# The last quarter of each feed-forward weight block kept whole and multiplied in fp32, without GpSimd

## What was changed

GpSimd's loop is gone. The last piece of each block is neither rounded nor split: the loads are the same, and TensorE multiplies the fp32 weights of that piece with the fp32 activations, one product in the place of three. So ScalarE rounds three pieces of a block, VectorE makes three differences of a block as before, and `hT_lo`, `fT_hi` and `fT_lo` cover three quarters of what they covered. In `up` the whole slices are k = 6 and 7; in `down` the whole slice (k = 3) comes first and waits for ScalarE's evacuation alone, and the wait for `fT_lo` comes behind it.

```diff
--- before.py
+++ after.py
@@ -49,6 +49,7 @@
 FB = 512
 NB = FF // FB
 FF_PIECES = 4
+FF_WHOLE = {"up": 1, "down": 1}
 SMALL = 4 * 16
 ROUND_MAGIC = 1.5 * 2.0 ** 23
 TWO_PI = (6.28125, 0.0019350051879882812, 3.01991598e-07)
@@ -382,10 +383,18 @@
         FF_ORDER = [("up", 0), ("up", 1)]
         for nb in range(NB):
             FF_ORDER += [("down", nb)] + [("up", nb + 2)] * (nb + 2 < NB)
+        DOWN_SPLIT, UP_SPLIT = FF_PIECES - FF_WHOLE["down"], 2 * (FF_PIECES - FF_WHOLE["up"])
         FF_SLOTS, FF_HIS = len(ff_at), len(ff_hi_at)
 
         G_PIECES = KD // 2
-        WH_BASE, WL_BASE, FLP_BASE = NZ + 1 + 2 * GATES * G_PIECES, NZ + 2 * GATES, 2 * GATES * (G_PIECES - 1)
+        WH_BASE, WL_BASE = NZ + 1 + 2 * GATES * G_PIECES, NZ + 2 * GATES
+
+        def ff_split(n):
+
+            return FF_PIECES - FF_WHOLE[FF_ORDER[n][0]]
+
+        def ff_split_before(n):
+            return sum(ff_split(m) for m in range(n))
 
         def store_l(eng, queue, c):
             eng.wait_ge(s_le, c + 1)
@@ -597,12 +606,6 @@
                     pool.wait_ge(s_ge, GATES // 2 + j + 1)
                     nc.gpsimd.tensor_tensor(y_mla[:, cols], y_mla[:, cols], gate_b[:, cols], ALU.mult).then_inc(s_bv, 1)
 
-                for n in range(2 * NB):
-                    pool.wait_ge(s_wh, WH_BASE + FF_PIECES * (n + 1))
-                    piece = FF_PIECES - 1
-                    nc.gpsimd.tensor_tensor(ff_lo[n % FF_SLOTS][:, piece], ff[n % FF_SLOTS][:, piece], ff_hi[n % FF_HIS][:, piece].bitcast(F32),
-                                            ALU.subtract).then_inc(s_flp, 1)
-
             @block.scalar
             def _(act):
                 act.wait_ge(s_vcol, 16)
@@ -883,7 +886,7 @@
                     if n >= FF_HIS:
                         kind, nb = FF_ORDER[n - FF_HIS]
                         act.wait_ge(s_fm if kind == "up" else s_dn, nb + 1)
-                    for piece in range(FF_PIECES):
+                    for piece in range(ff_split(n)):
                         nc.scalar.activation(ff_hi[n % FF_HIS][:, piece], ff[n % FF_SLOTS][:, piece], ACT.Copy).then_inc(s_wh, 1)
 
                 nc.scalar.activation(stat[:, 61:62], eps[:, 0:1], ACT.Sqrt)
@@ -922,7 +925,7 @@
                         act.wait_ge(s_dn, nb - 1)
                     src = ps[(7, 0)[nb % 2]].rearrange("p (k q) -> p k q", q=OWN)
                     nc.scalar.activation(fT[:, nb % 2], src, ACT.Square)
-                    nc.scalar.activation(fT_hi[:, nb % 2], src, ACT.Square).then_inc(s_fte, 1)
+                    nc.scalar.activation(fT_hi[:, nb % 2, 0:DOWN_SPLIT], src[:, 0:DOWN_SPLIT], ACT.Square).then_inc(s_fte, 1)
 
                 act.wait_ge(s_hm, 2)
                 round_ff(2)
@@ -1250,8 +1253,8 @@
 
                 def lo_ff(n):
 
-                    for piece in range(FF_PIECES - 1):
-                        dve.wait_ge(s_wh, WH_BASE + FF_PIECES * n + piece + 1)
+                    for piece in range(ff_split(n)):
+                        dve.wait_ge(s_wh, WH_BASE + ff_split_before(n) + piece + 1)
                         nc.vector.tensor_tensor(ff_lo[n % FF_SLOTS][:, piece], ff[n % FF_SLOTS][:, piece],
                                                 ff_hi[n % FF_HIS][:, piece].bitcast(F32), ALU.subtract).then_inc(s_wl, 1)
 
@@ -1275,14 +1278,15 @@
                     nc.vector.tensor_tensor(hT[:, 4 * j:4 * j + 4], ps[1 + j].rearrange("p (k q) -> p k q", q=OWN),
                                             gain.unsqueeze(2).to_broadcast([P, KD // 2, OWN]), ALU.mult).then_inc(s_hte, 1)
                 dve.wait_ge(s_hn, 2)
-                nc.vector.tensor_tensor(hT_lo[:], hT[:], hT_hi[:].bitcast(F32), ALU.subtract).then_inc(s_hte, 1)
+                nc.vector.tensor_tensor(hT_lo[:, 0:UP_SPLIT], hT[:, 0:UP_SPLIT], hT_hi[:, 0:UP_SPLIT].bitcast(F32), ALU.subtract).then_inc(s_hte, 1)
 
                 dve.wait_ge(s_root, ROOT["h"])
                 dch(dve, nc.vector.reciprocal(stat[:, 5:6], stat[:, 4:5]))
                 for nb in range(NB + 1):
                     if nb:
                         dve.wait_ge(s_fte, nb)
-                        nc.vector.tensor_tensor(fT_lo[:, (nb - 1) % 2], fT[:, (nb - 1) % 2], fT_hi[:, (nb - 1) % 2].bitcast(F32),
+                        nc.vector.tensor_tensor(fT_lo[:, (nb - 1) % 2, 0:DOWN_SPLIT], fT[:, (nb - 1) % 2, 0:DOWN_SPLIT],
+                                                fT_hi[:, (nb - 1) % 2, 0:DOWN_SPLIT].bitcast(F32),
                                                 ALU.subtract).then_inc(s_fr, 1)
                     if nb == 1:
                         lo_ff(3)
@@ -1790,9 +1794,8 @@
 
 
                 def block_at(n):
-                    pe.wait_ge(s_wl, WL_BASE + (FF_PIECES - 1) * (n + 1))
-                    pe.wait_ge(s_flp, FLP_BASE + n + 1)
-                    return ff_hi[n % FF_HIS], ff_lo[n % FF_SLOTS]
+                    pe.wait_ge(s_wl, WL_BASE + ff_split_before(n + 1))
+                    return ff_hi[n % FF_HIS], ff_lo[n % FF_SLOTS], ff[n % FF_SLOTS]
 
                 def transpose_f(nb):
                     pe.wait_ge(s_fr, 2 * nb + 1)
@@ -1804,7 +1807,7 @@
 
                 def up(n, nb):
 
-                    w_h, w_l = (w[:].rearrange("p j (k d) -> p (j k) d", d=FB) for w in block_at(n))
+                    w_h, w_l, w_whole = (w[:].rearrange("p j (k d) -> p (j k) d", d=FB) for w in block_at(n))
                     if nb >= 2:
                         pe.wait_ge(s_fr, 2 * nb - 3)
                     for k in range(KD):
@@ -1812,25 +1815,34 @@
                             if k == 2:
                                 transpose_h(1)
                             pe.wait_ge(s_hn, 1 + 2 * k // KD)
-                        for m, w in enumerate((w_h, w_l)):
-                            mm(ps[3 + nb % 2], hT_hi[:, k, :], w[:, k, :], start=(k == 0 and m == 0), stop=False)
+                        if k < UP_SPLIT:
+                            for m, w in enumerate((w_h, w_l)):
+                                mm(ps[3 + nb % 2], hT_hi[:, k, :], w[:, k, :], start=(k == 0 and m == 0), stop=False)
+                        else:
+                            mm(ps[3 + nb % 2], hT[:, k, :], w_whole[:, k, :], start=False, stop=False)
                         if nb and k == KD // 2:
                             transpose_f(nb - 1)
                     pe.wait_ge(s_hte, 3)
-                    for k in range(KD):
-                        ins = mm(ps[3 + nb % 2], hT_lo[:, k, :], w_h[:, k, :], start=False, stop=(k == KD - 1))
+                    for k in range(UP_SPLIT):
+                        ins = mm(ps[3 + nb % 2], hT_lo[:, k, :], w_h[:, k, :], start=False, stop=(k == UP_SPLIT - 1))
                     ins.then_inc(s_fm, 1)
 
                 def down(n, nb):
-                    w_h, w_l = (w[:] for w in block_at(n))
-                    pe.wait_ge(s_fr, 2 * nb + 2)
+                    w_h, w_l, w_whole = (w[:] for w in block_at(n))
+                    slices = (*range(DOWN_SPLIT, FB // P), *range(DOWN_SPLIT))
+                    pe.wait_ge(s_fte, nb + 1)
                     for step in range(2 * FB // P):
 
-                        g, k = (step // (FB // P), step % (FB // P)) if nb == NB - 1 else (step % 2, step // 2)
-                        columns_ = slice(g * HALF, (g + 1) * HALF)
-                        for m, (st, w) in enumerate(((fT_hi, w_h), (fT_hi, w_l), (fT_lo, w_h))):
-                            ins = mm(ps[5 + g], st[:, nb % 2, k, :], w[:, k, columns_], start=(nb == 0 and k == 0 and m == 0),
-                                     stop=(nb == NB - 1 and k == FB // P - 1 and m == 2))
+                        g, at = (step // (FB // P), step % (FB // P)) if nb == NB - 1 else (step % 2, step // 2)
+                        k, columns_ = slices[at], slice(g * HALF, (g + 1) * HALF)
+                        if k >= DOWN_SPLIT:
+                            parts = ((fT, w_whole),)
+                        else:
+                            parts = ((fT_hi, w_h), (fT_hi, w_l), (fT_lo, w_h))
+                            pe.wait_ge(s_fr, 2 * nb + 2)
+                        for m, (st, w) in enumerate(parts):
+                            ins = mm(ps[5 + g], st[:, nb % 2, k, :], w[:, k, columns_], start=(nb == 0 and at == 0 and m == 0),
+                                     stop=(nb == NB - 1 and at == FB // P - 1 and m == len(parts) - 1))
                         if nb == NB - 1 and step == FB // P - 1:
                             ins.then_inc(s_hm, 1)
                         if nb == NB - 2 and step == FB // P - 1:
```

## What the kernel has to compute

```python
    merged = jax.nn.sigmoid(gate_a) * y_a + jax.nn.sigmoid(gate_b) * y_b
    h = h + merged @ w_out[l]
    f = rms_norm(h, norm_ffn[l]) @ w_ff_up[l]
    h = h + jnp.square(jax.nn.relu(f)) @ w_ff_down[l]
return rms_norm(h, norm_final)
```

## Baseline

| what | value |
| --- | --- |
| median of 3 runs | 579.33 us (577.83 to 581.79) |
| profiled execution, slowest core | 574.7 us span (cores 566.3 to 574.7) |
| PE busy | 488.3 us (85%) |
| DVE busy | 353.6 us (62%) |
| ACT busy | 295.0 us (51%) |
| POOL (GpSimd) busy | 178.8 us (31%) |
| L603, `ff_lo` on POOL, 16 instructions | 45.0 us, 2810 ns each |
| L1255, `ff_lo` on DVE, 48 instructions | 74.9 us, 1615 ns each |
| loads of `ff` blocks, 2048 KB each | 9.9 us (up), 9.4 us (down) to landing |

### One profiled run, no edit

How to read it: one execution, slowest core, us unless ns; L and a number is a source line. 1 busy time by engine, 2 the same in 40 slices (tenths; PEclk the granted TensorE clock), 3 DMA queues, 4 the chain that set the end, 5 groups by cost and what they waited for, 6 DMA issues and landing times.

```text
span 574.7 us, 9572 instructions; the slowest of 8 cores (566.3 to 574.7 us)
## 1 busy us (share of the span) xinstructions
PE 488.3 (85%) x4018; PEld 369.8 (64%) x4018; DVE 353.6 (62%) x494; ACT 295.0 (51%) x407; POOL 178.8 (31%) x148
## 2 busy tenths in 40 slices
PE   1559999999998788499658999999979994988885
PEld 1337787878777634277635788888854573767774
DVE  3898758585954179874214333443556499599972
ACT  3826664848573387223114454455336485466631
POOL 1771222132202049810103223222702154133330
PEclk9899999999998899789759999999989997899998
DMA  8810111113326980018870222652079998389200
GB/s 211 272 36 1 37 38 36 38 38 65 64 74 125 300 188 3 0 65 136 217 282 1 75 76 74 210 233 75 3 239 302 350 333 311 138 302 331 107 1 36
DMA packets 39564, 77.97 MB, mean 136 GB/s; under 512 B 30593, under 2 KB 30593, under 8 KB 35169
## 3 DMA queue, kind: packets, MB, share of 16 engines
q1 hardware_dynamic: 36354, 76.97, 43.1%
q10 hardware_dynamic: 3168, 0.39, 0.5%
HBM read 72.77 MB, written 3.67 MB: 133 GB/s over the span
## 4 chain that ended last, share of the span: by engine, by line
PE 56%; DVE 20%; DMA 9%; ACT 8%; issue 5%; SPq 1%; ACTq 1%; POOL 0%; DVEq 0%
PE bank L1327 16%; PE bank L1832 7%; PE bank L1682 4%; DVE ff_lo L1255 3%; ACT ff_hi L887 3%; DMA l_spill<-lst 3%; DVE fT_lo L1285 3%; PE bank L1619 3%; DVE xs L415 2%; PE bank L1783 2%; DVE xprod L413 2%; DVE u_lo L960 2%; DMA xT<-in_xT 2%; PE bank L1369 2%; PE bank L1647 2%
## 5 line engine op out<-in xcount | busy, mean ns | idle before, releaser
L1327 PE MATMUL bank<-u_hi,w_hi 128*128 128x512 f32 x160 | 65.6, 410 | 22.2 <-DVE u_lo L960 22.2
L1255 DVE TENSOR_TENSOR ff_lo<-ff,ff_hi 128x1024 fp32r<-128x1024 f32 x48 | 74.9, 1615 | 9.3 <-ACT ff_hi L887 9.3
L887 ACT ACTIVATE ff_hi<-ff 128x1024 fp32r<-128x1024 f32 x64 | 62.3, 1048 | 33.7 <-PE bank L1832 28.3
L603 POOL TENSOR_TENSOR ff_lo<-ff,ff_hi 128x1024 fp32r<-128x1024 f32 x16 | 45.0, 2810 | 75.5 <-ACT ff_hi L887 75.5
L1327 PE MATMUL bank<-u_hi,w_lo 128*128 128x512 f32 x160 | 64.1, 401 | 0.0
L1327 PE MATMUL bank<-u_lo,w_hi 128*128 128x512 f32 x160 | 64.1, 401 | 0.0
L577 POOL TENSOR_TENSOR wgate_lo<-wgate,wgate_hi 128x512 fp32r<-128x512 f32 x24 | 34.2, 1449 | 95.8 <-ACT wgate_hi L813 95.8
L1327 PEld LDWEIGHTS bank<-u_hi,w_hi 128*128 128x128 f32 x160 | 30.7, 192 | 32.8 <-DVE u_lo L960 13.3
L1832 PE MATMUL bank<-ff_hi,fT_hi 128*128 128x512 f32 x64 | 26.9, 420 | 17.6 <-DVE fT_lo L1285 17.6
L554 POOL CAST w_hi<-w_raw 128x1024 fp32r<-128x1024 f32 x8 | 8.9, 1116 | 88.1 <-DMA w_raw<-in_w_z 88.1
L1327 PEld LDWEIGHTS bank<-u_lo,w_hi 128*128 128x128 f32 x160 | 30.7, 192 | 7.4
(11 more groups left out here) (328 smaller groups left out, 1183.4 us busy)
## 6 DMA issues: line engine op xcount, KB each, us to landing
ff<-in_w_ff_up SPq DMA_DIRECT2D x8, 2048.0 KB, 9.9
ff<-in_w_ff_down SPq DMA_DIRECT2D x8, 2048.0 KB, 9.4
wgate<-in_w_gate SPq DMA_DIRECT2D x8, 1024.0 KB, 5.5
w_raw<-in_w_z SPq DMA_DIRECT2D x10, 512.0 KB, 4.3
own_slot<-in_w_own SPq DMA_DIRECT2D x5, 1024.0 KB, 9.0
xT<-in_xT SPq DMA_DIRECT2D x8, 512.0 KB, 12.1
wout<-in_w_out SPq DMA_DIRECT2D x2, 2048.0 KB, 15.0
wo_mla<-in_w_o_mla SPq DMA_DIRECT2D x1, 2048.0 KB, 12.9
```

Of the source, the lines that this page charges most:

```text
L603: nc.gpsimd.tensor_tensor(ff_lo[n % FF_SLOTS][:, piece], ff[n % FF_SLOTS][:, piece], ff_hi[n % FF_HIS][:, piece].bitcast(F32), ALU.subtrac ...
L887: nc.scalar.activation(ff_hi[n % FF_HIS][:, piece], ff[n % FF_SLOTS][:, piece], ACT.Copy).then_inc(s_wh, 1)
L1255: nc.vector.tensor_tensor(ff_lo[n % FF_SLOTS][:, piece], ff[n % FF_SLOTS][:, piece], ff_hi[n % FF_HIS][:, piece].bitcast(F32), ALU.subtrac ...
L1327: ins = mm(ps[2 * b + g], st[b][:, k, :], mv[:, k, t], start=(k == 0 and m == 0), stop=(k == KD - 1 and m == 2))
```

## Timing with the edit

The kernel now needs 2.6% less time.

The changed kernel takes 564.77 us (median of 4 runs) beside 579.18 us before. The ratio is 0.9742, with a 95% interval of 0.9709 to 0.9776: 2.6% faster, which is 14.4 us by the medians. One execution of the changed kernel (575.64 us) ran with two cores at a lower granted clock; it counts in the median but not in the ratio, so the two differ slightly, here and in some of the experiments.

The account below looks back on a forecast made before the run. TensorE was taken to bound the feed-forward stage; -18.1 (idle) - 2.5 (slow clock) + 5.4 (fp32 products) + 2 (switching, remaining waits) = -13.2 us, from 579.3 to 566 us, range 562.5 to 570.5.

Parts of the forecast that it names:

- two engines that both take longer on a shared path: VectorE's fT_lo beside GpSimd's ff_lo: 2.49 us in place of 0.60 us, which looks like a shared path to memory.
- TensorE's pauses would go: Feed-forward stage: almost all of TensorE's 18.1 us standing still, nearly all before down products waiting for fT_lo, should go.
- The 0.60 us that it gave an undisturbed `fT_lo`: VectorE in the feed-forward stage: fT_lo takes 0.60 us with nothing in its way, 2.49 us in a later block's chain.
- The slow clock behind the long pause would go: After TensorE's wait of about 8 us: 13 products at 0.42 us in place of 0.23 us, 2.5 us saved.
- The price of the fp32 products: TensorE: 0.86 us per fp32 product; 32 whole products cost 27.5 us against 22.1 us for 96 split, 5.4 us more.
- Two us for switching and remaining waits: TensorE: 2 us added for switching between fp32 and fp32r products and for waits that stay.
- The loads: A 12.2 us pair of blocks asks some 344 GB/s for 4 MB; loads may fall short, but six slots leave slack.
- The sum: Whole kernel: -18.1 - 2.5 + 5.4 + 2 = -13.2 us, from 579.3 to 566 us.
- The other side: fT_lo and roundings late without GpSimd, waits stay, 5.4 us come on top: 585 us; slower by over 1%, chance 0.02.

## Review

### Why the prediction was right

**The main cause.** GpSimd's subtraction for the fourth piece blocked VectorE's, and TensorE stood in front of the down products until VectorE's `fT_lo` was done. With GpSimd's work taken out of the kernel before, and the difference of that piece left out of the result, the time fell to 561.03 us (ratio to the kernel before 0.9672, interval 0.9642 to 0.9703) and TensorE's idle time in the feed-forward stage from 18.3 to 0.6 us, although ScalarE's work and the order of the slices were untouched. TensorE did not wait for GpSimd's own result: none of its idle time there ended with a GpSimd instruction.

The blocking cost time in two ways. In five blocks `fT_lo` itself was blocked (2.5 us in place of 0.7 us), and TensorE stood 1.7 us each time. In the first blocks the `ff_lo` ahead of `fT_lo` were blocked too: six of them took 10.7 us, against twice 3.5 us where nothing blocks them, and there TensorE stood 7.9 us at a stretch.

**How the blocking looks.** Rows of the kernel before, from the timelines of VectorE and GpSimd (start us, us):

```profile
500.73 2.48 DVE L1285 TENSOR_TENSOR fT_lo<-fT,fT_hi 128x512 fp32r<-128x512 f32 x1 [0.31 <-ACT fT_hi L925]
499.81 2.85 POOL L603 TENSOR_TENSOR ff_lo<-ff,ff_hi 128x1024 fp32r<-128x1024 f32 x1 [13.09 <-ACT ff_hi L887]
...
463.60 3.43 DVE L1255 TENSOR_TENSOR ff_lo<-ff,ff_hi 128x1024 fp32r<-128x1024 f32 x1
463.09 2.86 POOL L603 TENSOR_TENSOR ff_lo<-ff,ff_hi 128x1024 fp32r<-128x1024 f32 x1 [12.78 <-ACT ff_hi L887]
```

GpSimd's first instruction ends at 502.66 us and `fT_lo` at 503.21 us, 0.55 us later; the second ends at 465.95 us and `ff_lo` at 467.03 us, 1.08 us later. Alone, `fT_lo` takes 0.68 us and `ff_lo` 1.22 us. With the fp32 products alone put into the kernel before, `fT_lo` is shorter, 0.55 us when alone, and meets GpSimd in the same way:

```profile
502.50 2.34 DVE L1285 TENSOR_TENSOR fT_lo<-fT,fT_hi 128x384 fp32r<-128x384 f32 x1 [0.31 <-ACT fT_hi L925]
501.58 2.85 POOL L603 TENSOR_TENSOR ff_hi<-ff,ff_hi 128x1024 fp32r<-128x1024 f32 x1 [12.12 <-ACT ff_hi L887]
```

It ends 0.41 us behind GpSimd's instruction. All three end behind GpSimd's by their own length less 0.13 or 0.14 us. So VectorE's instruction does not run slower; it stands until GpSimd's is over and then runs at its full rate. The prediction had the cause, but as two engines that both take longer on a shared path; the rows show one standing still for the other. The Trainium skill, SBUF — State Buffer, section "SBUF: two separate sides", says just this: the pair of ports that the two engines share is "an exclusive lock, not a bandwidth split", also for a VectorE instruction with two SBUF inputs against a GpSimd instruction that reads SBUF. By that rule, the trace agrees: 2.48 us in place of 0.68 us. VectorE's relu of `f`, which reads the matmul result from PSUM, took 0.74 us beside a GpSimd instruction (473.18 us, inside 472.03 to 475.53 us), as in every other block.

**TensorE's pauses would go: right.** Predicted were almost all of 18.1 us; its idle time in the stage fell from 18.3 to 0.6 us. The 0.5 us that ScalarE's `hT_hi` costs were there before. The prediction counted on GpSimd's silence, the shorter rounding and the new slice order together; the first alone did it. The 0.60 us that it gave an undisturbed `fT_lo` was a row of the chain that ended last, which leaves out the overlap with the instruction before; the whole instruction takes 0.68 us.

**The slow clock behind the long pause would go: right.** Before, the granted clock was 0.50 (1.2 GHz) from 487.5 to 493 us, after TensorE had stood for 8 us; in the changed kernel it is 1.00 (2.4 GHz) through the stage. Predicted were 2.5 us, and the down block behind the long pause took 2.5 us more than the next one (kernel before, start us, us):

```profile
487.42 8.33 PE bank L1832 x24
...
503.35 5.83 PE bank L1832 x24
```

TensorE's busy time with the same number of products was 97.1 us before and 93.8 us with GpSimd silent. Of these 3.3 us the slow clock has 2.5. The other 0.8 us, which the prediction did not have, are about 0.1 us for each of the seven waits; no run takes them apart.

**The price of the fp32 products: right.** Predicted were 0.86 us for one and 5.4 us in all. One took 0.86 us (four records in 1.72 us). With GpSimd silent, four roundings and the old slice order, TensorE's busy time was 93.8 us without them and 99.45 us with them: 5.6 us. The shorter rounding and the whole slice in front give 1.0 us of it back (98.4 us), as TensorE then no longer comes to a down block just when `fT_lo` ends; the prediction had no term for that. The Trainium skill, FP8 and Floating Point Precision, section "TensorE Precision Notes", counts four passes through the array for true fp32. The trace shows two records for each product, and 0.86 us against 0.23 us for one fp32r product, 3.7 times as long.

**Two us for switching and remaining waits: this step failed.** Nothing of it came: the one wait left, 0.5 us, was there before. Four fp32 records and 18 fp32r products of a down block take 5.84 us, and 4 x 0.43 + 18 x 0.23 = 5.86 us: switching between the kinds costs nothing that can be seen.

**The loads: right.** The prediction put a pair of blocks at 12.2 us (its terms add to 12.1 us) and asked whether the loads could give some 344 GB/s. The pairs took 12.1 to 12.2 us. In two of them the loads moved 327 and 316 GB/s at a DMA share of 1.00 and 0.97, less than was asked, and the slots made up for it: no engine of the stage waited for a load.

**The sum.** In the stage, -17.7 (idle) - 3.3 (slow clock and the 0.8 us) + 5.6 (fp32) - 1.0 (rounding and order) = -16.4 us, where the trace of the slowest cores shows 113.6 to 97.3 us, -16.3 us, and the medians of the eight cores 112.9 to 97.3 us, -15.6 us. The prediction had -13.2 us. Its terms missed by 3.2 us in all, mostly in one direction, and the 2 us that did not come are the largest part. The median time moved by -14.4 us, to 564.77 us, within the range of 562.5 to 570.5. That the forecast of 566 us came as close as 1.2 us is in part luck: 1.2 to 1.9 us of the stage's gain do not show in the time, which is no more than the ratio's interval (+-1.9 us) leaves open.

**What the other parts of the change do.** They were not what ended the waits, but they pay for GpSimd's silence. With no piece whole and all four differences on VectorE the kernel took 568.59 us (0.9837): `fT_lo`, short again, stood behind a fourth `ff_lo`, and a pair of blocks took 12.4 us. Keeping the piece whole, with the new order, costs TensorE 4.6 us and takes the pair to 12.2 us. With the fourth rounding and the old slice order put back into the changed kernel it took 563.0 us (0.9748, against 0.9742), and the stage 98.4 us in place of 97.3 us: while GpSimd is silent, the shorter rounding and the new order bring 1.1 us of the stage and nothing that the time shows. With GpSimd's subtraction put back into the changed kernel it took 569.9 us (0.9853), and the waits came back in the first blocks alone, where three `ff_lo` took 7.8 us in place of 3.5 us; in the steady blocks the shorter rounding and evacuation and the whole slice in front, together, hid the contention. The parts of the gain therefore do not add: GpSimd's silence is worth 20.9 us of the stage in the kernel before (113.6 to 92.7 us), and 5.3 us in the changed one (102.6 to 97.3 us).

**The other side did not come.** The rival was that the waits had a reason without GpSimd and the fp32 products came on top, 585 us. The fp32 products alone, GpSimd still working, did make the kernel slower: 580.99 us (1.0069, interval 1.0031 to 1.0106), with 13.6 us of waits left.

### What to carry to other kernels

When a short VectorE instruction on the chain takes several times its usual length, lay GpSimd's timeline beside it. An end shortly behind the end of a GpSimd instruction, by about its own undisturbed length (here 0.55 us for 0.68 us), points to blocking. Moving even a quarter of the elementwise work to GpSimd can then cost more than it saves: the same work done by VectorE itself made the kernel before 1.6% faster. Dropping that work by multiplying a piece in fp32 (0.86 us against three products of 0.23 us) is worth it where the engine that would do it makes TensorE wait for longer than the products cost: here the stage took 97.3 us in place of 101.6 us. When a step on the chain has several remedies, try each alone: their gains do not add.

### What was unexpected in the hardware

With all differences of every block on VectorE and no GpSimd, every `ff_lo` took 1.21 to 1.23 us, and with GpSimd the longest took 3.4 us, while the median stayed at 1.22 us: contention falls on single instructions in full, not on all in part. The mean of a group (1615 ns before) hides it. And a narrower instruction is not spared: `fT_lo` with 384 columns in place of 512 took 2.34 us in place of 2.47 us when it met GpSimd, and 0.55 us in place of 0.68 us when it did not.
